# A decoder step's mixing stage: its loop over 17 tiles unrolled as a software pipeline, its projection as three rounded products

## What was changed

The stage's turns are written out. Each engine's program runs over all turns with its own offset: TensorE turns the convolution's tile t + 3, projects tile t and turns x1 of tile t - 2 in one turn; VectorE takes the routing of tile t - 3 in steps between its other operations. Most tiles get two buffers. The projection multiplies rounded parts: w_o is split once into high and low (`cast_wo`, `split_wo`, with the factors of `subln` folded in), the turned mix is split for every tile (ScalarE's copy, VectorE's subtraction), and three products are summed. The normalisations go to ScalarE as scale and bias; SiLU is Sigmoid on ScalarE and a multiplication on GpSimd; GpSimd also adds the two biases. In the routing the group mask is made by match_replace in place of an index and a comparison. A stage ahead gets a clearing of semaphores, and some semaphores are declared in another place. The diff, cut to its core:

```diff
--- before.py
+++ after.py
...
+        wo_high, wo_low = sb("w_o_high", [P, KT, D], F32R), sb("w_o_low", [P, KT, D], F32R)
...
+        c_in, o_in, x_in = two("c_in", [P, H, P]), two("o_in", [P, C]), two("x_res", [P, D])
+        square, mean_sq, o_rms, o_rstd = (sb("square", [P, C]), two("mean_square", [P, H]),
+                                          two("o_rms", [P, H]), two("o_rstd", [P, H]))
+        cst, cmv, ccf = sb("c_stats", [P, 6]), sb("c_meanvar", [P, 2]), two("c_coef", [P, 3])
+        cn, cgate = two("c_norm", [P, C]), two("c_gate", [P, C])
+        mix, mT_high, mT_low = two("mix", [P, D]), two("mix_highT", [P, KT, P], F32R), two("mix_lowT", [P, KT, P], F32R)
+        res, x1, x1T = two("residual", [P, D]), two("x1", [P, D]), sb("x1T", [P, KT, P])
+        lst, lmv, lcf = sb("l_stats", [P, 2, 6]), sb("l_meanvar", [P, 2]), two("l_coef", [P, 3])
+        sig, sel, srt = two("sigmoids", [P, E]), sb("selection", [P, E]), sb("group_sorted", [P, EG, 8])
...
+            def load_c(t):
+                wait(sp, c_turned, t - 1)
+                sp.dma_start(c_in[t % 2][:], g.convT.rearrange("i p t -> p i t")[:, :, t * P:(t + 1) * P]
+                             ).then_inc(c_arr[t % 2], 16)
...
+            for n in range(4):
+                sp.dma_start(wo[:, 2 * n:2 * n + 2, :],
+                             g.w_o[0].rearrange("(k p) n -> p k n", p=P)[:, 2 * n:2 * n + 2, :]).then_inc(wo_in[n], 16)
+                if n == 0:
+                    load_c(1)
+                    load_o(1)
...
+            for t in range(TT + 1):
+                if t + 4 < TT:
+                    load_o(t + 4)
+                if real(t - 1):
+                    store_x1(t - 1)
+                if t + 4 < TT:
+                    load_c(t + 4)
...
-            def project(half):
+            def project(t, half):
+                wait(pe, res_done, 2 * (t - 1) + half + 1)
+                u = t % 2
                 for k in range(KT):
...
+                    nc.tensor.matmul(p_ps[half][:], mT_high[u][:, k, :], wo_high[:, k, halves[half]], start=(k == 0),
+                                     stop=False)
+                    nc.tensor.matmul(p_ps[half][:], mT_high[u][:, k, :], wo_low[:, k, halves[half]], start=False,
+                                     stop=False)
+                    mm = nc.tensor.matmul(p_ps[half][:], mT_low[u][:, k, :], wo_high[:, k, halves[half]], start=False,
+                                          stop=(k == KT - 1))
                 mm.then_inc(projected, 1)
...
+            for t in range(-3, TT + 2):
+                if t == 0:
+                    pe.wait_ge(wo_split, KT)
+                    pe.wait_ge(w_in, 16 * 4)
+                if real(t):
+                    pe.wait_ge(m_split, 2 * t + 2)
+                    project(t, 0)
+                if real(t + 1):
+                    turn_mix(t + 1)
+                if real(t - 2):
+                    turn_x1(t - 2)
+                if real(t):
+                    project(t, 1)
+                if real(t + 3):
+                    turn_c(t + 3)
+                if real(t - 2):
+                    route_products(t - 2)
...
+            def cast_wo():
+                act.wait_ge(scale_ready, 2)
+                for k in range(KT):
+                    if k % 2 == 0:
+                        act.wait_ge(wo_in[k // 2], 16)
+                    nc.scalar.activation(wo_high[:, k, :], wo[:, k, :], ACT.Copy,
+                                         scale=sub[:, 0:1] if k < H else 1.0).then_inc(wo_cast, 1)
+            for t in range(-2, TT + 2):
+                n = t + 2
+                if real(n):
+                    act.wait_ge(o_arr[n % 2], 16 * (n // 2 + 1))
+                    wait(act, o_coef, n - 1)
+                    for h in range(H):
+                        ins = nc.scalar.activation(square[:, h * P:(h + 1) * P], o_in[n % 2][:, h * P:(h + 1) * P],
+                                                   ACT.Square, scale=float(P) ** -0.5,
+                                                   accum_out=mean_sq[n % 2][:, h:h + 1])
+                    ins.then_inc(squared, 1)
+                if real(t - 1):
+                    u = (t - 1) % 2
+                    act.wait_ge(ln_var, t)
+                    wait(act, ln_coef, t - 2)
+                    nc.scalar.activation(lcf[u][:, 2:3], lmv[:, 1:2], ACT.Sqrt, bias=eps[:]).then_inc(ln_root, 1)
+                if real(n):
+                    act.wait_ge(squared, n + 1)
+                    nc.scalar.activation(o_rms[n % 2][:], mean_sq[n % 2][:], ACT.Sqrt, bias=eps[:]).then_inc(o_root, 1)
+                    act.wait_ge(c_var, n + 1)
+                    wait(act, c_coef, n - 1)
+                    nc.scalar.activation(ccf[n % 2][:, 2:3], cmv[:, 1:2], ACT.Sqrt, bias=eps[:]).then_inc(c_root, 1)
+                if real(t - 1):
+                    u = (t - 1) % 2
+                    act.wait_ge(ln_coef, t)
+                    nc.scalar.activation(res[u][:], res[u][:], ACT.Identity, bias=lcf[u][:, 1:2], scale=lcf[u][:, 0:1]
+                                         ).then_inc(ln_normed, 1)
+                if real(n):
+                    act.wait_ge(c_coef, n + 1)
+                    wait(act, mixed, n - 1)
+                    nc.scalar.activation(cn[n % 2][:], c_ps[:], ACT.Identity, bias=ccf[n % 2][:, 1:2],
+                                         scale=ccf[n % 2][:, 0:1]).then_inc(c_normed, 1)
+                    act.wait_ge(o_coef, n + 1)
+                    wait(act, m_turned, 2 * (n - 1))
+                    for h in range(H):
+                        ins = nc.scalar.activation(mix[n % 2][:, h * P:(h + 1) * P], o_in[n % 2][:, h * P:(h + 1) * P],
+                                                   ACT.Copy, scale=o_rstd[n % 2][:, h:h + 1])
+                    ins.then_inc(o_scaled, 1)
+                if t == -2:
+                    cast_wo()
+                if real(t + 1):
+                    wait(act, projected, 2 * t)
                     for half in range(2):
...
+                        act.wait_ge(m_turned, 2 * (t + 1) + half + 1)
+                        nc.scalar.copy(mT_high[(t + 1) % 2][:, 4 * half:4 * half + 4, :],
+                                       m_ps[half][:].rearrange("p (k t) -> p k t", k=4)).then_inc(m_high, 1)
+                if real(t - 2):
+                    wait(act, routed, t - 2)
                     for half in range(2):
...
+                        act.wait_ge(x_turned, 2 * (t - 2) + half + 1)
                         nc.scalar.copy(x1T[:, 4 * half:4 * half + 4, :],
                                        x_ps[half][:].rearrange("p (k t) -> p k t", k=4)).then_inc(x_copied, 1)
...
+                if real(n):
+                    act.wait_ge(c_shifted, n + 1)
+                    nc.scalar.activation(cgate[n % 2][:], cn[n % 2][:], ACT.Sigmoid).then_inc(c_gated, 1)
+                if real(t - 2):
+                    act.wait_ge(routed, t - 1)
+                    wait(act, route_done, t - 3)
+                    nc.scalar.activation(sig[t % 2][:], r_ps[:, 0:E], ACT.Sigmoid).then_inc(r_sig, 1)
+        @block.gpsimd
+        def _(pool):
+            pool.wait_ge(first_in, 16 * 3)
+            for t in range(-2, TT + 1):
+                n = t + 2
+                if real(n):
+                    pool.wait_ge(c_scaled, n + 1)
+                    nc.gpsimd.tensor_tensor(cn[n % 2][:], cn[n % 2][:], cb[:], ALU.add).then_inc(c_shifted, 1)
+                if t == 1:
+                    pool.wait_ge(w_in, 16 * 4)
+                if real(t - 1):
+                    u = (t - 1) % 2
+                    pool.wait_ge(ln_scaled, t)
+                    wait(pool, x_turned, 2 * (t - 2))
+                    wait(pool, x1_out[u], 16 * ((t - 1) // 2))
+                    nc.gpsimd.tensor_tensor(x1[u][:], res[u][:], ln_b[:], ALU.add).then_inc(x1_ready, 1)
+                if real(n):
+                    pool.wait_ge(c_gated, n + 1)
+                    wait(pool, m_turned, 2 * (n - 1))
+                    nc.gpsimd.tensor_tensor(mix[n % 2][:, C:D], cn[n % 2][:], cgate[n % 2][:], ALU.mult
+                                            ).then_inc(mixed, 1)
...
+            def split_wo():
+                for k in range(KT):
+                    dve.wait_ge(wo_cast, k + 1)
+                    if k < H:
+                        nc.vector.scalar_tensor_tensor(out=wo_low[:, k, :], in0=wo[:, k, :], scalar=sub[:, 0:1],
+                                                       in1=wo_high[:, k, :], op0=ALU.mult, op1=ALU.subtract
+                                                       ).then_inc(wo_split, 1)
+                    else:
+                        nc.vector.tensor_tensor(wo_low[:, k, :], wo[:, k, :], wo_high[:, k, :], ALU.subtract
+                                                ).then_inc(wo_split, 1)
+            def coefficient(mean, out, done):
+                a = step(nc.vector.reciprocal(out[:, 0:1], out[:, 2:3]))
+                yield
```

(243 more changed lines are left out.)

187 lines of the change are left out of this document (25 added, 162 removed).

## What the kernel has to compute

```python
o = rms_norm(attend(q, k, v, lam), subln_g) * (1.0 - lam_init)          # 4 heads x 128
c = silu(layer_norm(conv(u) + b_dw, conv_ln_g, conv_ln_b))              # 512 channels
mix = concatenate([o, c], axis=-1) @ w_o                                # 1024 x 1024, float32
x1 = layer_norm(alpha * x + mix, ln1_g, ln1_b)
scores = sigmoid(x1 @ w_router)                                         # 64 experts
# selection = scores + b_router; the best 4 of 8 groups by their two best; the best 8 experts in them
# weights = scores of those 8 / their sum * 2.5
```

## Where the time went without the edit

| | |
|---|---|
| time, median of 3 | 4392.95 us |
| lowest, highest | 4379.84, 4406.06 us |
| span of the profiled execution | 4406.8 us |
| run whose own time lies nearest to that span | 4406.06 us |
| mean granted TensorE clock | 0.930 |
| busy: PE, DVE, ACT, POOL | 3781.5, 2218.8, 1567.3, 1214.7 us |
| the stage: first load issued, first projection, last projection's end, next stage's first operation | 1875.2, 1905.9, 2300.2, 2321.9 us |

### Its profile

The page is one execution under the profiler, slowest core; times in us unless marked ns, Lnnn a source line. Parts: engine busy times, 40 slices in busy tenths (PEclk is TensorE's granted clock), DMA queues, the critical chain, the costliest instruction groups (busy, mean ns, idle before and its releaser), DMA issues. The chain is left out here.

```text
span 4406.8 us, 68669 instructions
## 1 busy us (share of the span) xinstructions
PE 3781.5 (86%) x20727; PEld 2487.4 (56%) x20729; DVE 2218.8 (50%) x4209; ACT 1567.3 (36%) x3225; POOL 1214.7 (28%) x1019
## 2 busy tenths in 40 slices
PE   7999995888699888868882879999999999999960
PEld 4444444666566665534441656667666676677640
DVE  1701995777555554446655234444444443434538
ACT  1011113666445444333331224433434333433420
POOL 0012200000133333300002754444444444444430
PEclk9999997999899998978886999999999999999985
DMA  3013426330399999932214249987888876877956
GB/s 109 17 48 121 154 64 164 77 78 11 124 407 397 389 406 373 372 116 64 65 54 131 91 132 256 282 247 185 224 214 244 246 190 157 239 169 189 269 131 215
DMA packets 362775, 817.67 MB, mean 186 GB/s; under 512 B 32488, under 2 KB 212072, under 8 KB 327270
## 3 DMA queue, kind: packets, MB, share of 16 engines
q0 software_dynamic: 121760, 487.71, 36.3%
q1 hardware_dynamic: 240846, 327.71, 23.5%
HBM read 659.59 MB, written 156.10 MB: 185 GB/s over the span
## 5 line engine op out<-in xcount | busy, mean ns | idle before, releaser
L1588 POOL DMA_INDIRECT y_s<-y_rows,scatter_now x322 | 543.9, 1689 | 419.2 <-DVE scatter_now L1757 231.9
L1647 PE MATMUL y_ps<-down_w,hiddenT 128*128 (+1 forms) x1416 | 638.5, 594 | 1.3 <-DVE y_rows L1758 1.3
L1656 PE MATMUL gate_up_ps<-gu_high,x_highT 128*128 128x512 f32 x1416 | 574.1, 405 | 31.0 <-DVE x_lowT L1739 23.2
L198 PE MATMUL p_bank<-xT,wcol 128*128 128x512 f32 (+1 forms) x1600 | 592.9, 531 | 2.5 <-ACT rows L300 1.1
L1658 PE MATMUL gate_up_ps<-gu_high,x_lowT 128*128 128x512 f32 x1416 | 557.6, 394 | 0.0
L1657 PE MATMUL gate_up_ps<-gu_low,x_highT 128*128 128x512 f32 x1416 | 556.5, 393 | 0.0
L198 PEld LDWEIGHTS p_bank<-xT,wcol 128*128 128x128 f32 x1600 | 279.1, 191 | 299.3 <-issue 296.8
L1647 PEld LDWEIGHTS y_ps<-down_w,hiddenT 128*128 128x128 f32 x1416 | 255.5, 190 | 257.0 <-issue 256.4
L1745 DVE TENSOR_TENSOR gu_low<-gu_raw,gu_high 128x1024 fp32r<-128x1024 f32 x260 | 301.1, 1221 | 111.3 <-ACT gu_high L1695 107.5
L1580 POOL DMA_INDIRECT x_rows<-x_s,gather_now x179 | 179.8, 1004 | 582.9 <-DVE gather_now L1733 515.8
L1767 DVE TENSOR_TENSOR hidden<-silu_gate,gate_up_ps 128x256 f32<-128x256 f32 x177 | 74.2, 419 | 517.0 <-ACT silu_gate L1717 517.0
(11 more groups left out here) (268 smaller groups left out, 5394.5 us busy)
## 6 DMA issues: line engine op xcount, KB each, us to landing
gu_raw<-in_w_gate_dram SPq DMA_DIRECT2D x64, 1024.0 KB, 12.1
gu_raw<-in_w_up_dram SPq DMA_DIRECT2D x64, 1024.0 KB, 15.9
down_w<-in_w_down_dram SPq DMA_DIRECT2D x64, 1024.0 KB, 7.0
wcol<-in_w_in_dram SPq DMA_DIRECT2D x20, 512.0 KB, 3.9
x_s<-x SPq DMA_DIRECT2D x17, 512.0 KB, 2.8
out_dram<-rows POOLq DMA_DIRECT2D x8, 1024.0 KB, 7.7
x_res<-in_x_prompt_dram SPq DMA_DIRECT2D x16, 512.0 KB, 3.5
y_s<-y_rows SPq DMA_DIRECT2D x32, 256.0 KB, 2.0
```

The source lines that it names most:

```text
L198: mm = nc.tensor.matmul(bank[c][:, 0:n], wcol[u][:, k, :], xT[:, k, s:s + n], start=(k == 0), stop=(k == KT - 1))
L1588: pool.indirect_dma_start(out=g.y[half], out_offset=bass.IndirectOffsetOnAxis(ap=to[half][:], axis=0), in_=y[half][:], in_offset=None, com ...
L1647: mm = nc.tensor.matmul(y_ps[half][:], hT[:, k, :], down[:, w(half, k)], start=(k == 0), stop=(k == F // P - 1))
L1656: nc.tensor.matmul(out, x_high[:, k, :], both(gu_high, k), start=(k == 0), stop=False)
```

## Forecast, written ahead of the run

TensorE was taken to bound the mixing stage: 16.2 us a tile in place of 23.88, 130 us less over 17 tiles, with about 8 taken back by splitting w_o. Sum -122 us: 4271 us, from 4235 to 4325.

## On the chip

The kernel now needs 2.9% less time.

| | before | after |
|---|---|---|
| time, median | 4399.51 us | 4268.13 us |
| lowest, highest | 4379.84, 4407.16 us | 4263.25, 4268.48 us |
| ratio, 95% interval | | 0.9705, 0.9681 to 0.9729 |
| span of the profiled execution | 4406.8 us | 4266.5 us |
| first load of the stage to first projection | 30.7 us | 34.8 us |

What follows compares the result with a forecast made beforehand.

Steps and rivals of the forecast that it cites:

- TensorE for the bound: Mixing stage: TensorE sets the tile's 23.88 us and after the change needs 15.2 us, with all other engines below it.
- foreseen 5.2: Mixing stage, GpSimd: it gets 2048 columns a tile, 5.2 us at 2.6 per 1024.
- A rounded product: Mixing stage's projection: each product takes 0.232 us, from 24 of the same rounded kind between 3503.07 and 3508.41.
- the halves of 10 and 7.03 us: Projection before the change: the half behind TensorE's wait takes about 10 us, the warm one 7.03.
- 1 us a turn for waits: Mixing stage: 1 us a tile allowed for waits, so 16.2 us in place of 23.88, 130 us less over 17 tiles.
- TensorE's own work: Mixing stage: TensorE needs 15.2 us a tile for products, router and turned tiles.
- the 48 products: Mixing stage's projection: 48 rounded products take 11.1 us where two float32 halves took 17.
- the router and the turned tiles: Mixing stage, TensorE: these stay, 3.05 us plus 1.04 for x1, as much as the mix's turning.
- Splitting w_o: Before the first projection: some 10 us of casts, partly under the loads, takes back about 8 us.
- VectorE's normalised residual: Mixing stage before the change: TensorE waits 3.01 us for it; two buffers and later offsets remove the wait.

## Looking back

### Why the prediction was right

Main cause: TensorE, which sets the mixing stage's turn, lost a wait of about 3 us, the half-speed clock behind it, and nearly a fifth of its products' time. The turn went from 23.88 to 15.13 us, 8.75 us less. From the first projection to the last one's end the stage fell by 143.5 us (394.3 to 250.8), the way to the first projection grew by 4.1, and the profiled span fell by 140.3 (4406.8 to 4266.5).

- **What bounds the stage.** The prediction took TensorE for the bound, with the other engines below it. That held: after the change TensorE is busy for 15.13 of 15.13 us, VectorE for 12.15, ScalarE for 10.25, GpSimd for 4.94 (foreseen 5.2).
- **The three parts of 8.75 us.** With the wait filled by useless turnings, the kernel before had a turn of 20.93 us: 2.95 is the clock. With the new pipeline but float32 products the turn was 17.71 us and the kernel took 4310.55: 2.58 is the kind of product (15.13 against 17.71). What lies between 20.93 and 17.71, 3.22 us, is the wait with its handing over: in the run with the wait filled, the useless turnings and what was left of the wait still took 3.18 us (2024.63 to 2027.81). So, counted in this order, seven tenths of the gain are the pipeline's and three the products'. Neither the rounded products alone in the kernel before nor the normalisations moved to ScalarE alone were measured.
- **The products.** A rounded product was priced from another stage at 0.232 us, and 23 of them here take 5.36 us (2009.84 to 2015.20), 0.233 each. The float32 half of 8 products takes 6.9 us, 0.86 each, 3.7 times a rounded one. The Trainium skill ("FP8 and Floating Point Precision", TensorE Precision Notes) gives true FP32 four passes through the array; the ratio of 3.7 measured here is near that, and three rounded products save nearly a fifth of the float32 one.
- **The clock.** The prediction told the halves of 10 and 7.03 us apart as behind the wait and warm; the granted clock shows it, 1.00 ahead of the wait and 0.50 behind it, and it stays at 1.00 when the wait is filled. By the Trainium skill ("TensorE: Matmul & The Clock Gate", What's actually happening) the default state is throttled and activity releases it; the trace agrees, at 0.50 after 3 us without products and 0.99 from the first projection on after the change.
- **Where the sum was off.** It allowed 1 us a turn for waits, and there were none: 16.2 us was foreseen and 15.13 measured, 18 us over the stage. TensorE's own work, foreseen as 15.2 us, came that near because two errors cancel: the 48 products took 11.33 us and not 11.1, the router and the turned tiles 3.80 and not 4.09. Splitting w_o was to take back 8 us; the way to the first projection grew by 4.1 (34.8 us in place of 30.7), with the casts partly under the loads, as ScalarE waited 0.73, 0.37 and 0.73 us for w_o's later parts. What splitting alone takes was not measured. By the profiled spans the gain is 140 us and not 122, and by the medians 131. That the forecast of 4271 us lies 3 us from the measured 4268 is luck in part: it started from a median of 4393, which is 4399.5 with a fourth run.
- **What was misread.** The prediction put the wait down to VectorE's normalised residual, the name in the profile's row. In the program the projection waits for ScalarE's copies of the turned mix and for the residual's second half of the tile before; that half was written by 2014.25, the copies ended at 2019.43, and the product started at 2019.58. The named operation merely ended near that moment, at 2019.52; with the copies moved ahead of the root it began at 2036.73, after the product's start at 2035.04. The copies stood behind two table loads of 1.28 us. The new order, which turns and copies the mix of tile t + 1 while the second half of tile t is multiplied, removes either wait, so that the number didn't suffer.
- **Parts that carried nothing.** With SiLU as one Silu (a third table load a turn) and the biases on VectorE the kernel took 4265.18 us, as with the change whole. In that run both engines still have 3.6 us or more to spare in a turn of 15.14.

### What to carry to other kernels

Price a pipeline by the engine that would be busy throughout: the sum of its own work in a turn was the new turn to within 0.1 us, once two buffers and offsets had put every round trip under its products. A wait of TensorE can cost more than its length, when the granted clock falls behind it; here 3 us of wait cost 6. It need not: with ScalarE's copies moved, the half behind the one wait of 1.76 us ran at the full clock. Before moving work off an engine, see whether that engine sets the turn: here SiLU and the biases could stay where they were.

### What the runs showed of the hardware that was not expected

**Two of VectorE's small operations end with GpSimd's.** Two operations of 64 columns took five to seven times as long after the change. The groups of VectorE, after:

```profile
L1389 DVE TENSOR_SCALAR weight<-raw_weights,weight_recip 128x64 f32<-128x64 f32 x13 | 23.7, 1820 | 0.0
L1383 DVE TENSOR_SCALAR chosen<-hits,valid 128x64 f32<-128x64 f32 x12 | 15.3, 1273 | 0.0
```

The same two with GpSimd idle, SiLU and biases being elsewhere:

```profile
L1359 DVE TENSOR_SCALAR chosen<-hits,valid 128x64 f32<-128x64 f32 x13 | 3.3, 251 | 0.0
L1365 DVE TENSOR_SCALAR weight<-raw_weights,weight_recip 128x64 f32<-128x64 f32 x12 | 3.0, 248 | 0.0
```

One turn after the change, VectorE's operations beside GpSimd's:

```profile
2017.28 1.37 DVE L1383 TENSOR_SCALAR chosen<-hits,valid 128x64 f32<-128x64 f32 x1
2017.30 1.30 POOL L1295 TENSOR_TENSOR c_norm<-c_norm,conv_b 128x512 f32<-128x512 f32 x1 [8.94 <-DVE c_norm L1443]
2019.86 2.40 POOL L1304 TENSOR_TENSOR x<-residual,ln_b 128x1024 f32<-128x1024 f32 x1 [1.27 <-DVE residual L1447]
2020.36 1.95 DVE L1389 TENSOR_SCALAR weight<-raw_weights,weight_recip 128x64 f32<-128x64 f32 x1
2022.23 0.68 DVE L1455 TENSOR_TENSOR mix_lowT<-mix_ps,mix_highT 128x512 fp32r<-128x512 f32 x1
```

The first ended at 2018.65 and GpSimd's addition at 2018.60, the second at 2022.31 and GpSimd's next at 2022.26. Not every operation is held up: the subtraction at 2022.23 ran beside GpSimd's multiplication (1.28 us from 2022.22) and took 0.68 us, and the two subtractions of a turn took 0.67 and 0.69 with GpSimd idle. The Trainium skill ("Advanced Engine Details and Errata", VectorE Performance Modes, Mode Summary) says that VectorE's second port to SBUF is shared with GpSimd and that operations in its two-port modes and GpSimd's block each other; the trace agrees for these two, at 1.0 and 1.6 us each, though it doesn't show which mode they ran in. In the turns shown the two took 3.32 us in place of 0.50, which is more than the 1.91 us of additions (0.69 and 1.22) that VectorE was spared. So moving these to GpSimd left VectorE busier, 12.15 us against 11.06.

**The low clock's cost differs behind the same wait.** In the kernel before with ScalarE's copies moved ahead of the root, five waits in a row were of 2.83 us, and the half behind them took 8.54, 8.83, 10.12, 10.20 and again 8.54 us, against 7.13 at the full clock.

**A table load at the head of a loop's turn.** In that same kernel a plain copy got a table load of 1.28 us once it stood first in the loop's turn, and the turn had four loads in place of three. In the unrolled kernel after the change no copy of the turn shown has one.
